# Input projection with three channel tiles in its first two slabs, and another order of row maxima, scans and state sums

## What was changed

The first two slabs load 384 early columns of `w_x` instead of 256, and `x_early` computes tile 2 for them too, so `x_late(2)` starts at slab 2. The late columns come in three loads instead of two. Tile 2 takes PSUM banks 4 and 5 early, so the squares of all slabs but the first now go through banks 6 and 7 alone: ScalarE makes a square only after the one before it was added, and VectorE adds slab 7 after the low part of slab 6, not ahead of it. On VectorE scan 1 moves behind the first two row maxima, and each half of scan 3 behind the low part of a transposed unit. In group 2 the transposes T stand ahead of the state sums SSR. `spread_rstd` is unchanged.

```diff
@@ attention_steps
+        steps += [("T", v + 1)]
         if g == 2:
             steps += [("SSR",)]
-        steps += [("T", v + 1), ("R", 1) if last else ("S", 2 * g + 3), ("PV", v)]
+        steps += [("R", 1) if last else ("S", 2 * g + 3), ("PV", v)]
@@ build
-    EARLY, LATE = slice(0, 2 * P), slice(2 * P, RNN)
+    AHEAD = 2
+    def first_cols(k):
+        return slice(0, 3 * P if k < AHEAD else 2 * P)
+
+    def other_cols(k):
+        return slice(first_cols(k).stop, RNN)
@@ loads
-            load(wx_raw[:, k, EARLY], a["w_x"][k][:, EARLY], wx_in[k])
+            load(wx_raw[:, k, first_cols(k)], a["w_x"][k][:, first_cols(k)], wx_in[k])
...
-        for i in range(2):
-            ks = slice(4 * i, 4 * i + 4)
-            load(wx_raw[:, ks, LATE], a["w_x"][ks, :, LATE].rearrange("k p n -> p k n"), wx_rest_in[i])
-            if i == 0:
+        for i, ks in enumerate((slice(0, AHEAD), slice(AHEAD, 4), slice(4, KD))):
+            cols = other_cols(ks.start)
+            load(wx_raw[:, ks, cols], a["w_x"][ks, :, cols].rearrange("k p n -> p k n"), wx_rest_in[i])
+            if i == 1:
                 load(const[:, :], a["const"], const_in)
@@ TensorE, x_early
+            x_pass(0, 2, 4, 0, (0, 1), True, False)
+            x_pass(0, 2, 4, 2, (0, 1), False, False)
             for k in range(KD + 1):
+                tiles_of = (0, 1, 2) if k < AHEAD else (0, 1)
                 if 1 <= k < KD:
                     pe.wait_ge(wx_hi, k + 1)
                     pe.wait_ge(h_hi, k + len(FIRST))
-                    for c in tiles:
+                    for c in tiles_of:
                         x_pass(k, c, 2 * c, 0, (0, 1), False, False)
                     pe.wait_ge(wx_lo, k + 1)
-                    for c in tiles:
+                    for c in tiles_of:
                         x_pass(k, c, 2 * c, 2, (0, 1), False, False)
                 if k == KD - 1:
                     sum_squares()
                 if k != 1:
                     behind = max(k - 1, 0)
                     pe.wait_ge(h_lo, behind + 2)
-                    for c in tiles:
+                    for c in (0, 1, 2) if behind < AHEAD else (0, 1):
                         mm = x_pass(behind, c, 2 * c, 1, (0, 1), False, k == KD)
...
-        x_late(2, range(0, 1))
+        x_late(2, range(AHEAD, AHEAD + 1))
         spread_rstd()
-        x_late(2, range(1, KD))
+        x_late(2, range(AHEAD + 1, KD))
@@ ScalarE
         def square_slab(k):
-            if k >= 3:
-                act.wait_ge(xsq_added, k - 2)
-            act.activation(squares[:, :] if k == 0 else pair(4 + 2 * (k % 2)), x_raw[:, k, :], ACT.Square).then_inc(xsq_done, 1)
+            if k >= 2:
+                act.wait_ge(xsq_added, k - 1)
+            act.activation(squares[:, :] if k == 0 else pair(6), x_raw[:, k, :], ACT.Square).then_inc(xsq_done, 1)
@@ VectorE
-            dve.tensor_tensor(squares[:, :], pair(4 + 2 * (k % 2)), squares[:, :], ALU.add).then_inc(xsq_added, 1)
+            dve.tensor_tensor(squares[:, :], pair(6), squares[:, :], ALU.add).then_inc(xsq_added, 1)
...
-            elif k < KD - 1:
+            else:
                 add_squares(k)
-            if k == KD - 2:
-                add_squares(KD - 1)
             input_lo(k)
...
         gate_input(3)
-        scan(1)
         for step in steps:
             kind = step[0]
             if kind == "O":
+                scan(1)
                 scan(2)
             elif kind == "S":
                 row_max(step[1])
-                if step[1] == 3:
-                    scan_half(3, 0)
             elif kind == "T":
                 probs_lo(step[1])
-                if step[1] == 2:
-                    scan_half(3, 1)
+                if step[1] in (2, 3):
+                    scan_half(3, step[1] - 2)
```

More of the change, by code:

```diff
@@ L239, in build @@
     wx_in = [sem(f"wx_in{k}") for k in range(KD)]
-    wx_rest_in = [sem(f"wx_rest_in{i}") for i in range(2)]
+    wx_rest_in = [sem(f"wx_rest_in{i}") for i in range(3)]
     gate_in = [sem(f"gate_in{i}") for i in range(2)]
@@ L702, in late_weights_hi @@
         def late_weights_hi(k):
-            act.wait_ge(wx_rest_in[k // 4], 16)
-            act.activation(wx_h[:, k, LATE], wx_raw[:, k, LATE], ACT.Copy).then_inc(wx_rest_hi, 1)
+            act.wait_ge(wx_rest_in[0 if k < AHEAD else 1 + k // 4], 16)
+            act.activation(wx_h[:, k, other_cols(k)], wx_raw[:, k, other_cols(k)], ACT.Copy).then_inc(wx_rest_hi, 1)
         def latent_weights_hi():
@@ L1227, in _ @@
             pool.wait_ge(wx_in[k], 16)
-            split(wx_h[:, k, EARLY], wx_l[:, k, EARLY], wx_raw[:, k, EARLY], wx_hi, k + 1, wx_lo)
+            split(wx_h[:, k, first_cols(k)], wx_l[:, k, first_cols(k)], wx_raw[:, k, first_cols(k)], wx_hi, k + 1, wx_lo)
         for k in range(KD):
             pool.wait_ge(wx_rest_hi, k + 1)
-            pool.tensor_tensor(wx_l[:, k, LATE], wx_raw[:, k, LATE], f32(wx_h[:, k, LATE]), ALU.subtract).then_inc(wx_rest_lo, 1)
+            pool.tensor_tensor(wx_l[:, k, other_cols(k)], wx_raw[:, k, other_cols(k)], f32(wx_h[:, k, other_cols(k)]), ALU.subtract).then_inc(wx_rest_lo, 1)
             if k == 3:
```

## The computation

```python
h = rmsnorm(x, norm_in_g)
z = einsum('bsd,de->bse', h, w_in)
q_lat, kv_lat, k_rope, g_mla, x_rnn, g_rnn = split(z)
# attention: q and k from the latents, rope, chunk-causal softmax, values
y_mla = chunk_causal_attention(q_full, k_full, v)
# recurrence over the sequence, 512 channels
xr = causal_depthwise_conv(x_rnn, conv_w, conv_b)          # 4 taps
r, i = sigmoid(blockdiag(xr, w_a) + b_a), sigmoid(blockdiag(xr, w_x) + b_x)
log_a = -8 * r * softplus(-lru_param); a = exp(log_a)
u = sqrt(clip(1 - exp(2 * log_a), 1e-12)) * (i * xr)       # first token: factor 1
y_rnn = associative_scan(h[t] = a[t] * h[t-1] + u[t])
y = concat(rmsnorm(y_mla) * silu(g_mla), rmsnorm(y_rnn) * silu(g_rnn))
out = rmsnorm(x + einsum('bse,ed->bsd', y, w_out))
```

## The kernel as it stood

| what | before |
|---|---|
| time, median of 3 runs | 168.4 us (168.15 to 168.43) |
| time of the profiled execution | 167.01 us |
| its span, slowest core (all cores) | 165.1 us (162.9 to 165.1 us) |
| TensorE (PE) busy | 152.3 us, 92% |
| VectorE (DVE) busy | 111.8 us, 68% |
| ScalarE (ACT) busy | 103.5 us, 63% |
| GpSimd (POOL) busy | 78.5 us, 48% |
| DMA | 20.04 MB, mean 121 GB/s |
| share of TensorE in the chain that ended last | 59% |

### Its profile

How to read it: one execution, slowest core, us unless ns; L and a number is a source line. 1 busy time by engine, 2 the same in 40 slices (tenths; PEclk the granted TensorE clock), 3 DMA queues, 4 the chain that set the end, 5 groups by cost and what they waited for, 6 DMA issues and landing times.

```text
span 165.1 us, 2342 instructions; the slowest of 8 cores (162.9 to 165.1 us)
## 1 busy us (share of the span) xinstructions
PE 152.3 (92%) x846; PEld 120.2 (73%) x846; DVE 111.8 (68%) x173; ACT 103.5 (63%) x161; POOL 78.5 (48%) x100
## 2 busy tenths in 40 slices
PE   7667999999999999999999999998979999999940
PEld 7455888866867886895898356656968979998840
DVE  1677999545996946661426389998996666645571
ACT  3477979404404924893795999946987939952031
POOL 1256544689400001604670898090529975791220
PEclk9999988999999999999999999999999999999996
DMA  4799999699920004400000001932958000000003
GB/s 96 185 338 328 308 327 288 188 252 332 370 105 0 0 0 155 165 4 0 0 2 0 4 0 53 303 153 60 268 193 240 6 0 4 2 0 0 2 0 127
DMA packets 10219, 20.04 MB, mean 121 GB/s; under 512 B 1760, under 2 KB 6112, under 8 KB 10208
## 3 DMA queue, kind: packets, MB, share of 16 engines
q1 hardware_dynamic: 10064, 19.87, 38.1%
q10 hardware_dynamic: 144, 0.03, 0.1%
HBM read 19.37 MB, written 0.52 MB: 121 GB/s over the span
## 4 chain that ended last, share of the span: by engine, by line
PE 59%; DVE 16%; ACT 10%; DMA 6%; issue 3%; POOL 3%; SPq 2%; POOLq 0%; ACTq 0%
PE ps L349 25%; PE ps L624 7%; PE ps L461 6%; DMA wx_raw<-w_x 6%; PE ps L572 5%; PE ps L431 3%; DVE mh L995 3%; PE ps L557 3%; ACT probs L766 3%; PE ps L545 2%; PE ps L440 2%; DVE nmax L1011 2%; SPq L305 2%; PE ps L477 2%; PE ps L405 1%
## 5 line engine op out<-in xcount | busy, mean ns | idle before, releaser
L349 PE MATMUL ps<-h_l,wx_h 128*128 128x512 f32 x64 | 18.9, 401 | 1.2 <-DVE h_l L931 1.2
L349 PE MATMUL ps<-h_h,wx_h 128*128 128x512 f32 x60 | 18.4, 407 | 0.9 <-POOL wx_h L1170 0.9
L349 PE MATMUL ps<-h_h,wx_l 128*128 128x512 f32 x64 | 19.1, 398 | 0.0
L1017 DVE TENSOR_TENSOR ptl<-ps,pth 128x256 fp32r<-128x256 f32 x32 | 12.0, 417 | 8.6 <-ACT pth L773 8.6
L461 PE MATMUL ps<-wl,h_h 128*128 128x320 f32 x64 | 17.8, 353 | 0.0
L349 PEld LDWEIGHTS ps<-h_l,wx_h 128*128 128x128 f32 x64 | 12.2, 194 | 4.1 <-DVE h_l L931 1.7
L349 PEld LDWEIGHTS ps<-h_h,wx_h 128*128 128x128 f32 x60 | 11.4, 193 | 4.8 <-POOL wx_h L1170 1.3
L496 PE MATMUL ps<-w_gate,h_own 128*128 128x512 f32 x32 | 14.5, 595 | 0.0
L349 PEld LDWEIGHTS ps<-h_h,wx_l 128*128 128x128 f32 x64 | 12.3, 193 | 2.6
L684 ACT ACTIVATE h_h<-x_raw,par 128x1024 fp32r<-128x1024 f32 (+2 forms) x10 | 9.8, 975 | 7.0 <-DMA x_raw<-xT 7.0
L461 PE MATMUL ps<-wl,h_l 128*128 128x160 f32 x64 | 14.1, 241 | 0.0
(11 more groups left out here) (206 smaller groups left out, 405.1 us busy)
## 6 DMA issues: line engine op xcount, KB each, us to landing
w_gate<-w_gate SPq DMA_DIRECT2D x2, 2048.0 KB, 13.3
w_out<-w_out SPq DMA_DIRECT2D x2, 2048.0 KB, 10.0
x_raw<-xT SPq DMA_DIRECT2D x7, 512.0 KB, 9.9
wx_raw<-w_x SPq DMA_DIRECT2D x8, 128.0 KB, 9.3
wx_raw<-w_x SPq DMA_DIRECT2D x2, 512.0 KB, 13.9
w_ql<-w_ql SPq DMA_DIRECT2D x1, 1024.0 KB, 13.4
wq<-w_q SPq DMA_DIRECT2D x1, 768.0 KB, 5.9
wl_raw<-w_lat SPq DMA_DIRECT2D x1, 640.0 KB, 15.9
```

What stands on the lines that cost most here:

```text
L349: mm = pe.matmul(ps[:, b + half, :], l[:, k, P * c:P * c + P], r[:, k, HALF * half:HALF * half + HALF], start=(first and n == 0), stop=last)
L1017: dve.tensor_tensor(ptl[v % 3][:, c], ps[:, 2 + v % 2, c], f32(pth[v % 3][:, c]), ALU.subtract).then_inc(pt_lo, 1)
```

## On the chip

Run time went down by 0.91%.

| | before | after |
|---|---|---|
| time, median of 5 runs | 168.43 us (168.15 to 169.56) | 166.88 us (166.32 to 167.16) |
| ratio | | 0.9909, 95% interval 0.9885 to 0.9934 |
| span of the profiled execution, slowest core | 165.1 us | 164.9 us |
| spans of the other cores | 162.9 to 164.2 us | 161.8 to 164.9 us |
| TensorE busy (core of the page) | 152.3 us, 92% | 153.2 us, 93% |

The kernel is 1.5 us faster, which is what was forecast. The two profiled executions took 167.01 and 166.88 us; the one of before took less than any of its five timed runs, so the traces are compared by stages and by the median of the eight cores, not by their spans.

The account below looks back on a forecast made before the run. The prediction took TensorE, 92% busy, to bound the kernel. It summed 0.5 us from the projection and 1.0 us from the tail to 1.5 us off 168.4, giving 166.9 us, range 165.9 to 168.2.

Parts of the forecast that it names:

- Twelve matmuls fill 2.1 us of idle: Input projection: twelve matmuls of tile 2 cost 3.0 us, fill at most 2.1 us idle; 0.5 us of gain remains.
- The first convolution holds TensorE at the gates: First gates: TensorE waits for the convolution ending at 47.7 us; gates start at 47.7 instead of 48.2 us.
- 1.0 of the tail's 1.5 us stays: Row maxima, scans, unit 2: waits of 0.58 and 0.90 us go; 1.0 us credited after other waits.
- The squares in one pair of banks make it slower: Input projection: ScalarE and VectorE take turns, sum of squares over 1.4 us late, about 169.3 us; slower: chance 0.10.

Follow-up runs that it names:

- all four variants of the new projection: New projection with old tail order (ratio 1.0023), whole change (0.9909), whole change with three tiles in slab 0 only (0.9775), whole change with slab 1 of tile 2 late (0.9826).
- the new tail and the larger loads: Kernel before with the new order of maxima, scans and state sums plus the new loads and splits, matmuls and squares in old order: ratio 0.9926.
- the new tail alone: Kernel before with only the new order of row maxima, scans, half scans and state sums, old input projection: ratio 0.9786 in four runs.
- the whole change in its second series: The kernel after, unchanged, run again beside the kernel before on the same chip: 164.95 us, ratio 0.9883.
- two kernels with only six matmuls ahead: Kernel after with three channel tiles in slab 0 only (163.5 us, ratio 0.9775), or with loads kept and slab 1 of tile 2 late (163.76 us, 0.9826).

## Afterwards

### Why the prediction came out right in its sum and wrong in two of its terms

**Main cause.** The kernel became faster through the new order of row maxima, scans and state sums alone: with only that order changed, cores at full TensorE clock (the median span of all cores, in all runs, whose mean granted clock was 0.99 or more) took 161.2 us instead of 163.1, a gain of 1.9 us. The new input projection lost 1.2 us: alone it took 164.3 us. Together the two took 162.5 and 162.6 us in two series of runs, 0.5 us less than before in such cores.

**"Twelve matmuls fill 2.1 us of idle" was wrong.** The forecast added two waits of core 7, the slowest: 1.23 us ahead of the first low pass and 0.89 us ahead of slab 2. In the same trace the first was 0.3 to 1.3 us on the seven other cores, and the second existed on core 7 alone. This line of the kernel before (core 7) shows what lies behind the second:

```profile
13.31 1.15 ACT L684 ACTIVATE h_h<-x_raw,par 128x1024 fp32r<-128x1024 f32 x1 [1.54 <-DMA x_raw<-xT]
```

ScalarE waited for slab 2 to land, and its high part ended at 14.46 us, just ahead of the matmuls at 14.61 us. The profile puts TensorE's wait down to GpSimd, but by the order of the program the GpSimd split that ended there is slab 3's; the one for slab 2 had ended at 10.9 us. A wait for a load that lands late differs from core to core; a sum made with the largest doesn't hold on the other cores. Four of the twelve matmuls stand ahead of the first low pass, where there was a wait. The other eight came on top: from the first low pass to the sum of squares the new projection needs 20.1 us instead of 18.3, and eight matmuls at 0.227 us (0.91 us from start to start for four, back to back) are 1.8 us.

**"The first convolution holds TensorE at the gates" was right, and the sizes were wrong.** From the sum of squares a chain of roots, spreading, normalising and convolving takes 15.6 us to the gates, and this number is the same in all four variants of the new projection. Before, TensorE needed 16.8 us for its own matmuls in between, so the sum of squares could come 1.2 us later at no cost. The forecast had it 0.9 us later; it came 1.8 us later by the eight matmuls, and another 0.6 us by the later first low pass. (The median over all cores moved by 2.0 us only with the new projection alone, because three cores of the kernel before were late there themselves.) 1.8 - 1.2 = 0.6 us and those 0.6 us are the 1.2 us that the part costs. TensorE waits 1.4 us there, although the projection of tile 3 is next in its program and needs nothing of the convolution. The Trainium skill says in "PSUM — Partial Sum Buffer", section "Engine vs sequencer instructions", that matmuls start and complete in program order. The trace agrees: in the kernel after, on core 6, tile 3's 48 matmuls start at 51.93 us, behind the sixteen of the gates at 49.98 us.

The chain of waits of the kernel after (core 6, from start us, us, what) shows the path through these steps:

```profile
8.13 0.72 ACT h_h L694
8.85 0.96 ACT squares L702
...
9.83 2.31 DVE h_l L941 x2
...
12.19 22.31 PE ps L356 x88
34.49 1.73 PE ps L409 x16
...
48.55 1.30 DVE xr L974
49.85 0.14 issue
49.98 1.95 PE ps L441 x16
51.93 11.12 PE ps L356 x48
```

The 88 matmuls and the sum of squares are part of the chain, so each matmul put ahead of the sum of squares lengthens it.

**Not foreseen: the larger early loads.** The first two slabs load 64 KB more each, and the first low pass waits for slab 0's last piece through ScalarE's high part, its square and VectorE's low part, as the chain shows. With the new loads and splits but the old matmul order this pass started at 11.5 instead of 11.0 us and full-clock cores took 161.8 instead of 161.2 us. With the larger loads in slab 0 only, it started at 11.4.

**"1.0 of the tail's 1.5 us stays" was too low.** The forecast took two waits of TensorE, 0.58 us for the first probabilities and 0.90 us for the low part of unit 2, and let a third of them come back as other waits. Nothing came back. In the medians over the cores, from the gates to the first transposes 0.75 us were won (64.37 to 63.61 us), from there to the product of unit 2 0.9 us (8.5 to 7.6), and from there to the output projection 0.3 us (20.5 to 20.2), where the transposes ahead of the state sums hide the last small wait, which the prediction had left out. 0.75 + 0.9 + 0.3 = 1.95 us. This split is read from the stages; no run changed one of the three parts of the new order alone. VectorE was nearly full, and its total work was the same, but that doesn't make a loss. The scans have no reader on TensorE soon after them; moved behind a row maximum or a low part, they delay only what has slack.

**"The squares in one pair of banks make it slower" didn't happen.** ScalarE and VectorE do take turns: ScalarE waits 0.2 to 0.8 us for most squares. No kernel with the shared pair of banks shows a wait of TensorE at the sum of squares, and with six matmuls ahead, two of them behind the start of the first low pass, the stretch from there to the sum of squares is 18.7 us: the 18.3 us of before and 0.45 us for these two. The forecast's other figures for this case don't fit together: a sum of squares 1.4 us late would only have taken away the gain of the projection and left about 167.4 us; for its 169.3 us the gates would have had to come 1.9 us late. The sum of squares did come more than 1.4 us late, by the eight matmuls and the loads.

**The sum.** The forecast was -0.5 - 1.0 = -1.5 us. In cores at full clock the two parts measured alone give +1.2 - 1.9 = -0.7 us, and the two together -0.5 us (162.6 and 162.5 against 163.1 and 163.0 for the kernel before in its two series). That the time of the slowest core still fell by 1.5 us (ratio 0.9909; 0.9883 in the second series) is in part luck: the one term had the wrong sign, the other was too small, and 1 us or more of the fall is not in the mechanisms above. It lies in how far the slowest core stood above the median core of its run. That was 1.6 and 1.2 us for the kernel before (medians of two series), 1.4 us with the new tail and the larger loads, 0.9 to 3.1 us in the four runs of the new tail alone, and 0.65 to 0.9 us in the median with tile 2 in the first slabs: for the new projection alone, the whole change in its second series, and two kernels with only six matmuls ahead. One thing in the traces fits. Where tile 2 was computed late, 8 of 24 cores (three with the new tail alone, five with the larger loads, none before) had a mean granted clock of 0.83 or less between 12 and 20 us, all but one after a wait of 1.6 us or more ahead of the first low pass; where it was computed early, none of 40. So the filled wait may be worth more in the slowest core than in the median one; no run tests it, and it stays open. It doesn't hold in the first series of the whole change: there the slowest core stood 2.2 us above the median, and two cores had a mean clock of 0.96 to 0.98 in every run.

### What to carry to other kernels

In this kernel matmuls moved ahead of a producer were free only as far as they stood in a wait that every core has. Look at all cores before an idle time is entered in a sum; here the slowest core had one that no other core had. Measure the stretch from the producer to the next consumer twice, along TensorE and along the chain through the other engines: the difference (here 16.8 - 15.6 = 1.2 us) is all that the producer may slip, and here six matmuls ahead gained 0.8 us where twelve lost 0.6. On a full engine order counts, even with the work unchanged: long operations without an early reader belong behind the short ones that the bound engine waits for.

### What the runs showed of the hardware

TensorE's granted clock fell on two cores of one die for some microseconds while TensorE was busy without a break, and rose again without a pause of TensorE. In core 7 of the kernel before, busy since 14.6 us, it was 1.00 up to 21 us, 0.81 from 22 to 29 us and 1.00 again from 30 us on; four fp32r matmuls of 512 columns took 1.05 us from start to start there instead of 0.91. In the kernel after, cores 6 and 7 had 0.81 from about 20 to 34 us, while the six others kept 1.00. The windows view of the kernel after shows the stretch on core 7 and its absence on core 5 (columns: window, its length, busy us and instructions of PE, PEld, DVE, ACT, POOL, granted clock, DMA share, GB/s):

```profile
24.00:36.00 12.00, 12.00 (x56) 10.28 (x56) 6.34 (x6) 6.68 (x12) 3.25 (x4) 0.84 0.79 240
```

```profile
24.00:36.00 12.00, 12.00 (x62) 10.23 (x61) 6.15 (x6) 5.49 (x11) 5.88 (x7) 1.00 0.99 276
```

The mean of 0.84 holds the 0.81 and the last 1 to 2 us at 1.00; it lies between the levels of 1.2 and 2.4 GHz (0.5 and 1.0 of full speed). With TensorE equally busy the window of the core with the lower clock has 56 matmuls, the other 62. From the first low pass to the sum of squares cores 6 and 7 took 22.1 and 22.0 us, the others 20.0 to 20.3 us.
